# Differential attention: where the cached-key products stand, the order of maximum and mix, and the engine that scales a head's rows

### What does this kernel compute?

```python
def diff_attention(q, k, v, lam):
    def block(qi):                                  # 128 queries
        s = jnp.einsum("bqhmd,bkhmd->bhmqk", qi, k) * scale
        p = jax.nn.softmax(s, axis=-1)
        a = p[:, :, 0] - lam * p[:, :, 1]           # the two maps
        return jnp.einsum("bhqk,bkhe->bqhe", a, v)
...
def diff_output(o, subln_g, lam_init, w_out):
    o = rms_norm(o, subln_g) * (1.0 - lam_init)     # per head and token
    return o.reshape(B, L, D_MODEL) @ w_out
...
keys = concatenate([cached keys (128), k (1024)])   # 1152 keys for a latent token
```

### What was edited?

Three things change. The cached-key product of the first map leaves the first call of `scores` and is made in the second call, next to that of the second map, on the other half of the rows of the array; with it goes the semaphore that tells VectorE that the first map is complete. VectorE takes the first map's maximum before the mix and the second one behind it. The finished head's rows are multiplied by ScalarE, in four copies in each of two steps, in place of one multiplication by GpSimd, which still computes the roots; the transposes of a finished head move from step 2 to step 4 of the next head.

```diff
-        head_step = 2
+        head_step = 4
...
-                r = y.rearrange("p (t o) -> p t o", o=1).to_broadcast([P, 8, P])
-                tt(ohs[h % 2], ohs[h % 2], r, ALU.mult).then_inc(s("a.on"), 1)
-                pool.wait_ge(*at("a.on", h + 1))
+                pool.sem_inc(s("a.root"), 1)
...
+                    if m:
+                        mm(ps[:, 2, 0:P], qTa[far, h, q * P:(q + 1) * P], ckT[far, h, :],
+                           start=True, stop=True, tile_position=(0, 0)).then_inc(s("a.s"), 1)
+                        mm(ps[:, 5, 0:P], own, ckT[near, h, :], start=True, stop=True, tile_position=(64, 0))
                     for c in (0, 256):
                         mm(ps[:, 3 * m, c:c + 256], own, kTa[near, h, c:c + 256],
                            start=True, stop=True, tile_position=(64 * m, 0))
-                        mm(ps[:, 3 * m + 1, c:c + 256], other, kTs[h % 2][far, c:c + 256],
-                           start=True, stop=True, tile_position=(64 - 64 * m, 0))
-                    mm(ps[:, 3 * m + 2, 0:P], own, ckT[near, h, :],
-                       start=True, stop=True, tile_position=(64 * m, 0)).then_inc(s("a.s"), 1)
+                        i = mm(ps[:, 3 * m + 1, c:c + 256], other, kTs[h % 2][far, c:c + 256],
+                               start=True, stop=True, tile_position=(64 - 64 * m, 0))
+                    if m:
+                        i.then_inc(s("a.s"), 1)
...
+                def scaled(h, tiles):
+
+                    act.wait_ge(*at("a.root", h + 1))
+                    o = ohs[h % 2]
+                    for t in tiles:
+                        i = A(o[:, t, :], o[:, t, :], ACT.Copy, scale=gstf[:, 60 + t:61 + t])
+                    if tiles[-1] == 7:
+                        i.then_inc(s("a.on"), 1)
...
+                    if q in (head_step - 2, head_step - 1) and h:
+                        scaled(h - 1, range(4 * (q - head_step + 2), 4 * (q - head_step + 2) + 4))
...
                 gate_rows(1)
+                scaled(AH - 1, range(8))
...
-                def maxima(n):
+                def maxima(n, maps=range(2)):
...
-                    for m in range(2):
+                    for m in maps:
...
                 for n, (h, q) in enumerate(steps):
+                    if n + 2 < len(steps):
+                        maxima(n + 2, (0,))
                     if n + 1 < len(steps):
                         mix(n + 1)
                     if n + 2 < len(steps):
-                        maxima(n + 2)
+                        maxima(n + 2, (1,))
```

### What does the profiler show before the change?

How to read it: one execution, slowest core, us unless ns; L and a number is a source line. 1 busy time by engine, 2 the same in 40 slices (tenths; PEclk the granted TensorE clock), 3 DMA queues, 4 the chain that set the end, 5 groups by cost and what they waited for, 6 DMA issues and landing times. The chain is left out here.

```text
span 3644.5 us, 53056 instructions
## 1 busy us (share of the span) xinstructions
PE 3431.3 (94%) x21752; PEld 2713.4 (74%) x21752; DVE 1967.9 (54%) x4472; ACT 800.1 (22%) x1867; POOL 603.8 (17%) x714
## 2 busy tenths in 40 slices
PE   6999999888979999999989999999997999999995
PEld 2347554776459999999955446888844999999995
DVE  5653364896355445555323674888724555444442
ACT  2121200221121111111131004666612111111112
POOL 0120000031002222222200000111110122222221
PEclk9999999999979999999999999999998999999998
DMA  9840120423328888889840112000122688888885
GB/s 362 324 163 24 46 98 26 165 83 141 121 79 302 294 291 290 291 294 308 278 140 24 46 46 64 18 19 19 50 108 101 208 306 295 292 297 309 294 283 202
DMA packets 296244, 647.28 MB, mean 178 GB/s; under 512 B 12333, under 2 KB 28097, under 8 KB 294338
## 3 DMA queue, kind: packets, MB, share of 16 engines
q1 hardware_dynamic: 244546, 508.14, 38.3%
q0 software_dynamic: 51456, 135.75, 12.8%
HBM read 580.53 MB, written 57.02 MB: 175 GB/s over the span
## 5 line engine op out<-in xcount | busy, mean ns | idle before, releaser
L1429 PE MATMUL ps<-big,ring 128*128 128x144 f32 x8192 | 1029.3, 287 | 4.9 <-ACT big L1904 4.9
L1429 PEld LDWEIGHTS ps<-big,ring 128*128 128x128 f32 x8192 | 1012.9, 190 | 13.4 <-issue 12.7
L1453 PE MATMUL ps<-big,ring 128*128 128x144 f32 x4096 | 508.3, 286 | 0.0
L1453 PEld LDWEIGHTS ps<-big,ring 128*128 128x128 f32 x4096 | 504.6, 190 | 0.0
L2700 DVE TENSOR_TENSOR big<-big,ps 128x144 f32<-128x144 f32 x256 | 77.9, 304 | 431.6 <-ACT big L1917 428.1
L1917 ACT ACTIVATE big<-ps 128x144 f32<-128x144 f32 x256 | 74.5, 291 | 955.3 <-PE ps L1429 955.3
L1288 PE MATMUL ps<-ring,yT 128*128 128x512 f32 x576 | 252.9, 596 | 7.8 <-DVE yT L2470 3.5
L1042 PE MATMUL ps<-ring 128*128 128x512 f32 x576 | 250.2, 592 | 0.0
L782 POOL DMA_INDIRECT x_res<-big,yT x120 | 189.2, 1577 | 328.1 <-DVE big L2671 300.7
L1288 PEld LDWEIGHTS ps<-ring,yT 128*128 128x128 f32 x576 | 108.4, 191 | 138.9 <-issue 130.1
L743 POOL DMA_INDIRECT big<-x_gathered,yT x120 | 117.9, 983 | 553.7 <-issue 396.4
(11 more groups left out here) (465 smaller groups left out, 4549.7 us busy)
## 6 DMA issues: line engine op xcount, KB each, us to landing
ring<-in_moe_wg SPq DMA_DIRECT2D x64, 2048.0 KB, 10.1
ring<-in_moe_wu SPq DMA_DIRECT2D x64, 2048.0 KB, 13.2
ring<-in_moe_wd SPq DMA_DIRECT2D x64, 2048.0 KB, 11.3
ring<-in_w_mod SPq DMA_DIRECT2D x24, 2048.0 KB, 18.5
big<-aff_t POOLq DMA_DIRECT2D x30, 512.0 KB, 4.1
ring<-in_w_in_even SPq DMA_DIRECT2D x7, 2048.0 KB, 8.2
ring<-in_w_in_odd SPq DMA_DIRECT2D x6, 2048.0 KB, 7.8
big<-x_res POOLq DMA_DIRECT2D x24, 512.0 KB, 8.1
```

The source lines that it names most:

```text
L1429: last_mm = mm(ps[:, 3 + f % 2, g * CAP:(g + 1) * CAP], w[u - n0][:, k, c * P:(c + 1) * P], xsT[b][:, k, :], start=k == 0, stop=k == DK - 1)
L1453: last_mm = mm(ps[:, 5 + d % 2, 0:CAP], w[4 + d // 4][:, k, (d % 4) * P:(d % 4 + 1) * P], hid[:, k, :], start=k == 0, stop=k == DK - 1)
```

### How fast was the old version?

| | us |
|---|---|
| time, median of 3 | 3648.76 (3648.74 to 3649.1) |
| profiled execution, its own time | 3646.32 |
| its span | 3644.5 |
| TensorE busy (PE) | 3431.3 (94%) |
| VectorE busy (DVE) | 1967.9 (54%) |
| ScalarE busy (ACT) | 800.1 (22%) |
| GpSimd busy (POOL) | 603.8 (17%) |
| first to last score product of attention | 2235.6 to 2626.8 |
| one exponential of 128 x 1152 (L1989, mean of 128) | 1.218 |

### What happened to the run time?

The edit cost 0.92% of the run time.

The changed kernel takes 3682.41 us (median of 4, 3679.01 to 3684.55) against 3648.75 us before; the ratio is 1.0092 with a 95% interval of 1.0074 to 1.0109. It is slower, and both the time and the direction lie where the prediction put them.

The account below looks back on a forecast made before the run. The prediction took TensorE to bound attention before (5.85 us a step) and VectorE's waiting to set the changed step (6.4 us). +34 us for 62 steps, less 12, gave +22 to +26 us: 3673 us, range 3658 to 3690.

Parts of the forecast that it names:

- The new step of 6.4 us: Attention loop from VectorE's bank 7 copy through transposes, product, maximum, mix, second maximum: 6.23 us, 6.4 with three or four handoffs.
- a second loop, through the second map's exponential: In attention, a loop through that exponential (1.22 us), claimed about as long as the loop of 6.4 us.
- +34 us for 62 steps: Attention: VectorE's waiting sets the step, costing 62 x (6.4 - 5.85) = +34 us.
- TensorE as the bound before: Attention before the change: TensorE sets the step of 5.85 us, VectorE idling only about half a microsecond.
- the other outcome that the prediction allowed for: Attention waits overlap, TensorE bound at 5.65 us a step; 12 us from pairing, 12 from GpSimd: 3625 us; faster had 0.1.
- Minus 12 us for the scaling: Seven heads inside the attention loop, freed of GpSimd's scaling that slows VectorE, give back 7 x 1.74 = 12 us.
- ScalarE's pieces work in idle time: In attention, ScalarE gets eight small copies a head in time in which it idles; no cost was given.

### Why was the prediction right?

**The cause.** The changed kernel is slower because two of its parts meet: the first map's scores are complete only behind the eight transposes, and VectorE has put the mix behind the maximum that waits for them. A step (a head's 128 queries) now takes 6.39 us instead of 5.85. Neither part lengthens it without the other: with either one taken back, an ordinary step takes 5.85 us again. With the mix ahead of both maxima again, attention fell from 434.4 to 390.4 us and the kernel took 3642.6 us; with the first map's cached-key product back at its old place instead, attention fell to 394.2 us and the kernel took 3643.3 us. Each is 0.998 of the kernel before the change on the same chip; attention took 404.4 us there.

**The new step of 6.4 us: right.** The prediction added up VectorE's copy of a step's result out of PSUM bank 7, the transposes, the cached-key product, the maximum, the mix and the second maximum to 6.23 us, and with handoffs between engines to 6.4. The trace has 6.39. From the start of one of these to the start of the next it shows 0.45, 1.04, 0.59, 1.27, 1.78 and 1.27 us, where the prediction had 0.35, 1.09, 0.38, 1.31, 1.79 and 1.31: the handoffs that cost time are those from the copy to the transposes and from the product to the maximum. It named a second loop, through the second map's exponential, as about as long. That is so: with TensorE's wait for that exponential taken out of the way of the product, the step was still 6.35 us, so the first loop is 6.35 us long and the second one, which adds 0.04, 6.39. Its +34 us for 62 steps were +33 us in the trace.

**TensorE as the bound before: half the truth.** The prediction took TensorE for what sets the old step of 5.85 us. TensorE's work is that long: with the scaling moved alone it was busy for 249.93 of 250 us. But in the old order there is a second loop of the same length: first maximum, both exponentials, mix, next maximum, 5.85 us. With the paired products and the old order TensorE had less to do, and the step stayed at 5.85 us except for two steps a head. So the other outcome that the prediction allowed for, 5.65 us a step with 12 us won by the pairing, was not to be had by the pairing alone: beside the moved scaling, pairing in the old order made attention only 0.8 us shorter (390.4 against 391.2).

**Minus 12 us for the scaling: the term that failed.** The prediction subtracted 7 x 1.74 = 12 us, the stall of VectorE while GpSimd multiplies, read at one of the seven heads inside the loop. In the trace three of them show that (a small instruction takes 1.96 us instead of 0.22), the other four a stall of 1.52 us (the mix takes 2.94 us instead of 1.42): 11.3 us. In the old order that is sound: the scaling moved alone took 13.2 us out of attention, 1.6 of them from one step that ran partly at half the clock in the kernel before. But the prediction carried the price over into an order in which VectorE stands idle 1.4 us a step. There it is nothing: with the scaling put back on GpSimd in the changed kernel, attention was 434.4 us, the same. What the finished heads add beyond ordinary steps did fall, from 20.9 to 16.0 us (1.6 of the 4.9 are that one step), with either engine. In the new loop a head still adds 2.24 us, for another reason, which the timeline of the changed kernel suggests at a finished head; no run tests it:

```profile
2487.63 0.66 PE L1550 MATMUL ps<-ident_sb,hT 128*128 128x128 f32 x4 [0.49 <-DVE misc L2813]
...
2488.57 1.26 ACT L1999 ACTIVATE yT<-ps,lamc 128x512 f32<-128x512 f32 x2
...
2489.97 1.07 PE L1550 MATMUL ps<-ident_sb,hT 128*128 128x128 f32 x8 [0.61 <-ACT yT L1999]
...
2491.55 1.36 DVE L2782 TENSOR_REDUCE gst<-ps 128x1 f32<-128x1152 f32 x1 [3.64 <-PE ps L1532]
```

The head's transposes and ScalarE's two copies of them stand ahead of the next step's transposes, as before the change, but now VectorE's maximum waits behind all of them: 3.64 us instead of 1.40.

**The end of the stage: missed.** The prediction called ScalarE's pieces work in idle time. For the last head they are not: ScalarE reaches them only behind its copies of the gate rows, TensorE idles 3.02 us, and then runs at a granted clock of 0.72 on average over 12 us. The part behind attention grew by 6.1 us, for which the prediction had nothing. With the scaling of the last head alone back on GpSimd it took 1004.0 us, as before (1004.5), and the clock stayed at 1.00. That gain is shown for the stage and not for the whole: the run's time was 3683.1 us, and in its profiled execution the untouched part ahead of attention was 8.8 us longer.

**The sum.** The prediction had +34 - 12, and forecast 3673 us, 24 more than before. Between the first and the last copy out of bank 7 the traces show about +33 for the ordinary steps and -4.9 for the finished heads, +28.4 us in all; attention as a whole is +30.0, the part behind it +6.1 and the untouched part ahead of it -3.4, together the 32.7 us between the two spans. The scaling term was too large by 7 us and the end of the stage lacked 6. Both missed to the same side, so no error hid another, and the range up to 3690 us was wide enough for both.

### What carries over to other kernels?

When a semaphore moves to a later instruction of one engine, write down what that instruction waits for and what its consumer has queued behind the wait; if the two meet, add the loop up from durations, as here (6.23 us of work against a measured 6.39). A stall's price holds only for the order in which it was measured: the same 1.9 us of GpSimd cost 1.5 to 1.7 us where VectorE was needed and nothing where it was waiting. Work given to an idle engine still stands in that engine's program order, so look at what lies ahead of its last piece.

### What did the runs show of the hardware?

VectorE is held up by GpSimd's multiplication of 1.9 us in one place and not in the other. Beside it, a small instruction with two operands on SBUF took 1.96 us instead of 0.22, and at four other heads of the kernel before the mix, with two operands of 128 x 1152 on SBUF, took 2.94 us instead of 1.42. A maximum of 128 x 1152 out of PSUM, whose first 0.5 to 0.6 us ran beside it in the changed order, took 1.36 us, as it does elsewhere. The Trainium skill, "SBUF — State Buffer", section "Who interferes with whom", says that a VectorE instruction with two SBUF inputs contends with a GpSimd instruction that reads SBUF, and that one with at most one such input, outside the 2-port modes, does not; these durations agree.

An idle gap of 3.02 us on TensorE cost nearly as much again behind it: the granted clock, 1.00 of the full 2.4 GHz before the gap, was 0.72 on average in the 12 us from 2696 us, about a microsecond before its end, and 0.50 (1.2 GHz) in six of them, and the next 24 products of 128 x 512 took 13.25 us. With the gap gone 30 such products took 13.14 us, so 24 would take 10.5 and the low clock cost 2.7 us. Gaps of 0.97 us at the same place, in the kernel before and with the last head on GpSimd, left the clock at 1.00.
